# Row 0 of a gathered expert layer gets an index of its own, and the rows begin in the second buffer

## The diff under test

DVE now makes an index for row 0 as soon as the eight best of each half are known: the best expert of a token is the pair of the best key of either half, so no sorting of sums is needed. Two more DVE instructions on one column do that, and signal `best_made`. The index of the other seven comes where it came before. POOL waits for `best_made` ahead of row 0, and for `eight_made` ahead of row 1. The near buffers are taken in the order 1, 2, ..., 7, 0, so that the wait for `norm_out` stands ahead of row 7, which is now the first one in buffer 0.

```diff
-        queue = deque(("near", i) for i in range(HOME))
+        queue = deque(("near", i) for i in [*range(1, HOME), 0])
...
             chain(nc.vector.tensor_copy(i16f[:, :, 0:8], i16[:, :, 0:8]))
+            chain(nc.vector.scalar_tensor_tensor(out=idf[:, 0:1], in0=i16f[:, 0, 0:1], scalar=float(NK),
+                                                 in1=i16f[:, 1, 0:1], op0=ALU.mult, op1=ALU.add))
+            nc.vector.tensor_scalar(idx[:, 0, 0:1], idf[:, 0:1], float(l * NEXP), None, ALU.add
+                                    ).then_inc(sem("best_made"), 1)
...
-            chain(nc.vector.scalar_tensor_tensor(out=idf[:, 0:8], in0=selected[:, 0, 0:8], scalar=float(NK),
-                                                 in1=selected[:, 1, 0:8], op0=ALU.mult, op1=ALU.add))
-            nc.vector.tensor_scalar(idx[:, 0, 0:8], idf[:, 0:8], float(l * NEXP), None, ALU.add
+            chain(nc.vector.scalar_tensor_tensor(out=idf[:, 1:8], in0=selected[:, 0, 1:8], scalar=float(NK),
+                                                 in1=selected[:, 1, 1:8], op0=ALU.mult, op1=ALU.add))
+            nc.vector.tensor_scalar(idx[:, 0, 1:8], idf[:, 1:8], float(l * NEXP), None, ALU.add
                                     ).then_inc(sem("eight_made"), 1)
...
-                if s == 0:
-                    pool.wait_ge(sem("eight_made"), l + 1)
+                if s < 2:
+                    pool.wait_ge(sem("eight_made" if s else "best_made"), l + 1)
                 elif k == (0 if n else 8):
                     pool.wait_ge(sem("idx_made"), HEADS * l + n + 1)
-                if s == 0:
+                if rows.place[s] == ("near", 0) and rows.after[s] is None:
                     pool.wait_ge(sem("norm_out"), KD * (l + 2))
```

## The computation

```
def _peer(h, w_q, k1, k2, u_tab, v_tab):
    q = (h @ w_q).reshape(b, l, PEER_HEADS, 2, PEER_HALF)
    s1 = jnp.einsum('blhc,hnc->blhn', q[..., 0, :], k1, ...)
    s2 = jnp.einsum('blhc,hnc->blhn', q[..., 1, :], k2, ...)
    v1, i1 = lax.top_k(s1, PEER_TOPK)
    v2, i2 = lax.top_k(s2, PEER_TOPK)
    cand_s = (v1[..., :, None] + v2[..., None, :]).reshape(..., PEER_TOPK * PEER_TOPK)
    cand_i = (i1[..., :, None] * PEER_N_KEYS + i2[..., None, :]).reshape(..., PEER_TOPK * PEER_TOPK)
    top_s, pos = lax.top_k(cand_s, PEER_TOPK)
    idx = jnp.take_along_axis(cand_i, pos, axis=-1)
    g = jax.nn.softmax(top_s, axis=-1)
    ...
        u = jnp.take(u_tab, ix, axis=0)
        a = jax.nn.gelu(jnp.einsum('ted,td->te', u, hx), approximate=False)
        vv = jnp.take(v_tab, ix, axis=0)
        return jnp.einsum('te,ted->td', gx * a, vv)
```

## Baseline

| | value |
|---|---|
| median of 3 runs | 2610.54 us (2610.4 to 2611.49) |
| the profiled execution, its own time | 2613.03 us |
| its span | 2611.2 us |
| PE busy | 2300.7 us, 88% |
| DVE busy | 1540.6 us, 59% |
| POOL busy | 591.8 us, 23% |
| DMA, software queue (the gathers) | 536.90 MB of 777.45 MB |
| DMA share and rate, 1210 to 1232 us | 1.01, 423 GB/s |
| DMA share and rate, 1232 to 1320 us | 1.01, 420 GB/s |
| DMA share and rate, 1320 to 1500 us | 1.01, 419 GB/s |
| DMA share and rate, 1500 to 1830 us | 0.99, 410 GB/s |
| DMA share and rate, 1991 to 2100 us | 1.01, 420 GB/s |
| DMA share and rate, 2100 to 2560 us | 1.01, 416 GB/s |
| PE busy, 1232 to 1320 us | 85.83 of 88 us |
| PE busy, 1320 to 1500 us | 145.36 of 180 us |

### Profiler output for the unedited kernel

How to read it: one execution, slowest core, us unless ns; L and a number is a source line. 1 busy time by engine, 2 the same in 40 slices (tenths; PEclk the granted TensorE clock), 3 DMA queues, 4 the chain that set the end, 5 groups by cost and what they waited for, 6 DMA issues and landing times.

```text
span 2611.2 us, 24395 instructions
## 1 busy us (share of the span) xinstructions
PE 2300.7 (88%) x8188; PEld 1494.4 (57%) x8188; DVE 1540.6 (59%) x3753; ACT 748.1 (29%) x2150; POOL 591.8 (23%) x529
## 2 busy tenths in 40 slices
PE   8999999999999999998988778777989988777776
PEld 7678888876888888574543223322765533233322
DVE  3744642264545314356777777875376777677774
ACT  2322100122220003333333333433233333233333
POOL 0000000000000000004445354452024443544442
PEclk9999999999999999999999999999989999999999
DMA  7314586442428854119999999999559999999996
GB/s 300 129 68 190 202 328 262 175 150 97 181 108 314 314 194 158 69 65 410 419 421 420 417 418 415 406 421 401 226 204 421 420 421 421 418 414 415 403 421 273
DMA packets 92461, 777.45 MB, mean 298 GB/s; under 512 B 10288, under 2 KB 11440, under 8 KB 12080
## 3 DMA queue, kind: packets, MB, share of 16 engines
q0 software_dynamic: 73728, 536.90, 49.8%
q1 hardware_dynamic: 18608, 238.99, 23.9%
HBM read 774.80 MB, written 1.05 MB: 297 GB/s over the span
## 4 chain that ended last, share of the span: by engine, by line
DMA 26%; PE 17%; POOL 7%; DVE 5%; issue 5%; ACT 2%; POOLq 0%; another core or an unknown queue 0%; ACTq 0%
DMA weight_ring<-tables,arena 17%; DMA arena<-tables,arena 9%; PE misc L1467 6%; POOL arena L1637 5%; PE tile L302 3%; POOL weight_ring L1637 3%; PE tile L315 2%; PE tile L1376 1%; DVE weight_ring L1609 1%; DVE arena L1609 1%; PE tile L1421 1%; PE misc L1799 1%; PE tile L325 1%; PE tile L1776 0%; PE tile L1777 0%
## 5 line engine op out<-in xcount | busy, mean ns | idle before, releaser
L1467 PE MATMUL misc<-arena 128*128 128x512 f32 x1216 | 581.7, 615 | 147.0 <-ACT arena L1560 117.0
L1637 POOL DMA_INDIRECT arena<-tables,arena x304 | 354.2, 1165 | 807.2 <-DVE arena L1228 422.0
L1609 DVE CUSTOM_DVE_ANT_0 arena<-arena,memT 128x1024 f32<-128x1024 f32 x304 | 371.5, 1225 | 221.2 <-DMA arena<-tables,arena 190.7
L1467 PE MATMUL misc<-weight_ring,arena 128*128 128x512 f32 x832 | 392.6, 610 | 103.6 <-ACT arena L1560 86.8
L1467 PEld LDWEIGHTS misc<-arena 128*128 128x128 f32 x1216 | 225.5, 194 | 438.0 <-issue 246.3
L302 PE MATMUL tile<-xT,weight_ring 128*128 128x256 f32 x1792 | 388.6, 379 | 0.0
L302 PEld LDWEIGHTS tile<-xT,weight_ring 128*128 128x128 f32 x1792 | 340.3, 190 | 47.9 <-issue 1.8
L1467 PEld LDWEIGHTS misc<-weight_ring,arena 128*128 128x128 f32 x832 | 151.1, 192 | 318.8 <-issue 168.8
L1609 DVE CUSTOM_DVE_ANT_0 weight_ring<-weight_ring,memT 128x1024 f32<-128x1024 f32 x208 | 254.2, 1224 | 119.7 <-DMA weight_ring<-tables,arena 104.6
L1546 ACT ACTIVATE arena<-arena 128x2 f32<-128x2 f32 x258 | 52.5, 203 | 803.1 <-DVE arena L1609 683.8
L1637 POOL DMA_INDIRECT weight_ring<-tables,arena x208 | 232.0, 1115 | 111.3 <-issue 55.6
(11 more groups left out here) (289 smaller groups left out, 2344.5 us busy)
## 6 DMA issues: line engine op xcount, KB each, us to landing
weight_ring<-panels SPq DMA_DIRECT2D x109, 2048.0 KB, 7.8
arena<-tables,arena POOLq DMA_INDIRECT x304
weight_ring<-tables,arena POOLq DMA_INDIRECT x208
arena<-c_rows SPq DMA_DIRECT2D x2, 1024.0 KB, 22.3
weight_ring<-panels SPq DMA_DIRECT2D x1, 1536.0 KB, 11.1
cst<-consts SPq DMA_DIRECT2D x1, 1224.0 KB, 26.3
xT<-acts SPq DMA_DIRECT2D x1, 1024.0 KB, 4.9
memT<-acts SPq DMA_DIRECT2D x1, 1024.0 KB, 7.0
```

What stands on the lines that cost most here:

```text
L1467: ins = nc.tensor.matmul(M[2 * a + b][:, :], diag[:, s % NDIAG, :], slot(rows, s)[:, D + b * 512:D + (b + 1) * 512], start=first_row, stop ...
L1609: nc.vector.tensor_tensor_reduce(out=u, in0=u, in1=ht[:, n // PH, :], scale=1.0, scalar=0.0, op0=ALU.mult, op1=ALU.add, accum_out=dot[:, c ...
L1637: pool.indirect_dma_start(slot(rows, s), None, tables, bass.IndirectOffsetOnAxis(idx[:, n % 2, k:k + 1], 0)).then_inc(landing(rows, s), 16)
```

## Measured

The kernel needs nearly the same time, 0.28% less.

The changed kernel takes 2603.91 us, median of nine runs (2601.57 to 2604.7); the kernel before took 2610.84 us beside it, median of nine (2608.89 to 2612.46). The ratio is 0.9972, with a 95% interval from 0.9962 to 0.9982: faster by 6.9 us, and by 4.7 to 9.9 us within the interval. The profiled executions have spans of 2602.6 and 2611.2 us, 8.6 us apart.

What follows compares the result with a forecast made beforehand. The gathers, keeping the DMA engines full, were taken as the bound. A 6.1 us lead less 1 to 1.5 us run dry leaves 4.8 us per layer, 9.7 us over both: 2600.8 us, range 2597.0 to 2605.5.

Steps and rivals of the forecast that it cites:

- The start: Opening of the first layer's gathers: row 0's gather starts near 1167.1, 7 us earlier, and row 1's near 1170.5.
- The lead of the stream: Gathers at a layer's start: the stream of transfers is about 6.1 us ahead of the kernel before.
- What PE takes back: First rows: DVE's selection holds row 1's dot product, PE gains only 2.4 us, and its late buffers cost 1 to 1.5 us.
- The place: First layer near 1230 us: the gathers run dry for 1 to 1.5 us, waiting for buffers from PE.
- 4.8 us per layer, 9.7 us in all: Both expert layers: the gain left after the stream runs dry, giving 2600.8 us.
- The rival on the slow side: PE's first 27 us of rows at half clock: about 10 us lost per layer against 5 won, 2621 us; chance of slower 0.03.

## Afterwards

### Why the prediction was right, and where it was off

**The main cause.** A row is one gather of 1 MB, its dot product on DVE and its product on PE; the times of the layers are counted from ACT's copy of the layer's first scores to the dot product of row 64. The gathers keep the DMA engines full through most of both expert layers (some 420 GB/s), so a layer ends earlier by what their stream starts earlier, less what it loses later. The new buffer order took the first gather from behind the wait for the kept input (`xT`), whose source lies in the first buffer. With the order alone, row 64 of a layer was reached 3.7 and 3.6 us earlier; with the index alone, nothing was gained (2612.85 against 2612.21 us); both together gave 5.0 and 4.1 us. The early index is worth nothing while row 0 still waits for the kept input. With that wait out of its way the single profiles have 1.2 us more in the first layer and 0.4 in the second, no more than what parts the kernel before from the kernel with the index alone (0.6 and 1.1 us), which issue their first row at the same time; so what it adds isn't shown.

**The start, forecast to 0.1 us for the issues and 0.3 for the lead.** The forecast had the first gather 7 us earlier and the second near 5: measured 7.1 and 5.0 us, counted from the copy of the first scores. The lead of the stream was put at 6.1 us. Worked out from the bytes moved, it was 6.4 us in the first layer. When six of eight query products beside the first rows were left out, and nothing was lost later, 6.7 and 6.0 us were kept.

**What PE takes back.** The forecast was that DVE's selection holds the first dot product, so that PE gains 2.4 us only and its buffers come back too late for the lead. Measured: first dot product at 14.9 us instead of 15.2, PE's first product with a row 2.3 us earlier. The stream ran short for 1.4 us in the first layer (1.10 MB moved in 4 us where 1.68 fits), and in the second, by row 64, for about 0.7 us (393, 430, 414, 340 and 369 GB/s in the five stretches of 2 us from 1970 to 1980, 389 in the mean against 420). Three kernels show that this is cause and not company: with 1.7 us of extra work on DVE ahead of the first dot product, 1.5 us of the gain went in both layers; with 5.0 us, all but 0.5 us of it in the first layer and all of it in the second, though the gathers began as early; with most of the query products beside the first rows left out, the loss was gone.

**The place.** The hole was put near 1230 us. It came between 1216 and 1220 us, right behind row 17 and ahead of row 18, which waits for the buffer of row 10. The idle of PE near 1230, 2.09 us before, did close: PE is busy for all of the 10 us from 1226.

**What was off: the size.** The step "4.8 us per layer, 9.7 us in all" came out too large: the median fell by 6.9 us, with 4.7 to 9.9 in the interval, so that 9.7 stands just inside it. By the traces the two layers gave 5.0 and 4.1 us, 9.0 together before rounding, and the spans of the profiled executions are 8.6 us apart. The second layer is the term that was mis-sized, 4.1 for 4.8, while the first had 5.0. There the kernel before reached row 64 in 180.88 us, and the kernel with the index alone, which issues as the one before does, in 181.98; so 1.1 us of that is scatter of single executions. It isn't the lead: in the first 20 us behind the copy the kernel before moved 177 GB/s in the mean and the one after 303, which is again 6.0 us of full rate. But by the dot product of row 64 the one before had moved 71.2 MB and the one after 71.6, and 0.4 MB are 1.0 us: the two were not equally far ahead of the dot product there. In the profiled pair the parts outside the layers nearly cancel, as the first copy came 2.0 us later after the change and the way from the first layer's last dot product to the second copy took 1.7 us less. The rest, some 2 us between the layers' 9.0 and the median's 6.9, isn't explained. It is of the size by which the parts outside the layers differ from run to run (up to 4 us ahead of the first layer, up to 4 between the two). Whether the whole change is better than the order alone stays open too: by row 64 it is, by 1.2 and 0.4 us, and by the whole times it isn't (6.9 against 9.9 us under the kernels beside them, intervals of 4.7 to 9.9 and 6.5 to 13.6).

**The rival on the slow side** was that PE, idle ahead of the first row, stays at half clock for 27 us. It came true in small, and in the first layer only. These are PE's first products there from row 0 on, PE alone, after and then before:

```profile
1185.20 3.78 PE L1471 MATMUL misc<-arena 128*128 128x512 f32 x4 [5.08 <-ACT arena L1564]
1188.78 2.62 PE L1380 MATMUL tile<-arena,weight_ring 128*128 128x256 f32 x6
1191.23 1.88 PE L1471 MATMUL misc<-arena 128*128 128x512 f32 x4
```

```profile
1189.09 1.46 PE L1376 MATMUL tile<-arena,weight_ring 128*128 128x256 f32 x6
1190.39 1.88 PE L1467 MATMUL misc<-arena 128*128 128x512 f32 x4
```

Both first groups of four ran at the lower level (3.78 and 3.71 us, where 1.88 is usual). After the change most of the six query products did too, 2.62 against 1.46 us: 1.16 us lost, of a start 2.3 us earlier, so PE came to row 1 only 1.1 us earlier. In the second layer it was the other way round: the six took 1.93 us before and 1.46 after, and PE came to row 1 2.8 us earlier from a start 2.15 us earlier. Row 18 was issued earlier by the same 1.1 us in the first layer and 2.8 us in the second, and the hole is larger in the first. The Trainium skill, page "TensorE: Matmul & The Clock Gate", section "What's actually happening", has two levels for this clock, 1.2 and 2.4 GHz, and the doubled times in the trace agree.

### What to carry to other kernels

When a stream of transfers is full from its start to its end, look at what releases its first transfer and ask whether it is the data or only the place: here the index was there 4 us before the place was free, and another buffer order gave three quarters or more of the gain. Then ask for how many transfers the earlier start can run before it needs a buffer back from an engine that starts no earlier; what lies between the two is lost. For gains of a few us in thousands, count from an event next to the change, since parts that the change doesn't touch scatter by as much.

### What the runs showed of the hardware

- An earlier start of PE brings the full clock forward by more or less than itself. In the first layer PE had been idle for 5.1 us ahead of its first product instead of 7.4, started 2.3 us earlier, and lost 1.16 us of that to the lower clock: the mean granted clock in its first 7 us of rows was 0.75 before and 0.58 after. In the second layer it was 0.68 before and 0.77 after.
- The query panel of 2 MB needed 11.5 us from issue to landing beside a full stream (first layer, before) and 7.6 us after the change, when it fell into the hole. From 1218 to 1224 us its packets took 94% of the engines' time and the gathers' 3%. So it filled most of the time in which the gathers stood still, and was not free before. The Trainium skill, page "DMA: Bandwidth & Descriptors", section "Issuing engines are not separate DMA queues", says that transfers of all issuing engines share the same 16 DMA engines and interleave; both landing times and both shares agree with it.
- With the gathers of 8 KB per token the DMA engines kept up 410 to 423 GB/s over stretches of 22 to 460 us (kernel before). The same page of the Trainium skill, section "Where 436 GB/s comes from", has 435 GB/s as the ceiling of the ports, and these rates stay under it. That section of the Trainium skill also has a limit of about 358 GB/s on the HBM side for such transfers; the measured rates, with one core at work, lie above it, and here the measurement decides.
